# One-core hybrid block with 32 experts: the next expert's rows gathered and transposed inside the gate-up product, 2 MB loads from expert 28 on

### Which function is being tuned?

```python
logits = xt @ w_router + b_router
top_vals, top_idx = lax.top_k(logits, 4)
gates = jax.nn.softmax(top_vals, axis=-1)
...
def expert_block(args):
    toks, e = args
    xb = x_pad[toks]
    h = xb @ w_gate_up[e] + b_gate_up[e]          # 1024 -> 2 * 1024
    gate = jnp.minimum(h[:, :D_EXPERT], 7.0)
    lin = jnp.clip(h[:, D_EXPERT:], -7.0, 7.0)
    glu = gate * jax.nn.sigmoid(1.702 * gate)
    return ((lin + 1.0) * glu) @ w_down[e] + b_down[e]
...
out = jnp.zeros(...).at[tok_buf].add(y * g_buf)
```

### What was edited?

The gather of expert i+1 moves ahead of the third of the four pieces of the gate-up product of expert i, and the transposes of its rows ahead of the fourth. Between gate-up and down only scatter, bias, gates and activation transposes are left. ScalarE copies the gathered rows at once, but the copy of the transposed rows waits until the gate-up product has been read to its end (`h_done`), since it overwrites the operand of that product. The sigmoid comes behind that copy. Expert 28 is loaded in six pieces of 2 MB in place of three of 4 MB.

```diff
-    FIRST_DOUBLE, LAST_DOUBLE, BEFORE_LAST = 6, N_EXPERTS - 4, N_EXPERTS - 2
+    FIRST_DOUBLE, LAST_DOUBLE, BEFORE_LAST = 6, N_EXPERTS - 5, N_EXPERTS - 2
...
-            def rows_turned(item):
-
+            def rows_turned(item, free=False):
+
+                if not free:
+                    act.wait_ge(h_done, item)
                 act.wait_ge(xgT_ps, item + 1)
...
             def until_y(i):
 
+                gathered(i + 1)
+                rows_turned(i + 1)
                 sigmoid_of(i)
-                gathered(i + 1)
                 act_turned(i, ACT_T, BY)
-                rows_turned(i + 1)
...
             def gather(item):
 
                 pe.wait_ge(p_ready, item + 1)
+                if not (isinstance(item, int) and item == 0):
+                    pe.wait_ge(pgT_sb, item)
...
             def turn_rows(item):
 
                 pe.wait_ge(xg_sb, item + 1)
-                if not (isinstance(item, int) and item == 0):
-                    pe.wait_ge(pgT_sb, item + 1)
...
-            def gate_up(i, landed, first=False):
+            def gate_up(i, landed, first=False, between={}):
 
                 pe.wait_ge(xgT_sb, i + 1)
                 for j in range(GU_LOADS):
+                    between.get(j, lambda: None)()
                     w = landed(j)
...
+            def next_rows(i):
+
+                return {2: lambda: gather(i + 1), 3: lambda: turn_rows(i + 1)}
+
             def until_act_turned(i, extra=False):
 
-                gather(i + 1)
                 scatter_previous(i)
...
-                pe.wait_ge(xg_sb, i + 2)
+                pe.wait_ge(xgT_sb, i + 2)
                 gates_out(i)
                 act_turned(i, BY)
-                turn_rows(i + 1)
...
-                gate_up(i, landed, first=(at == 0))
+                gate_up(i, landed, first=(at == 0), between=next_rows(i))
...
-                gate_up(a, lambda j: landed(j))
+                gate_up(a, lambda j: landed(j), between=next_rows(a))
```

More of the change, by code:

```diff
@@ L801, in first_of @@
                 gathered(item)
-                rows_turned(item)
+                rows_turned(item, free=True)
             first_of(0)
```

### What does the profiler show before the change?

The page is one execution under the profiler, slowest core; times in us unless marked ns, Lnnn a source line. Parts: engine busy times, 40 slices in busy tenths (PEclk is TensorE's granted clock), DMA queues, the critical chain, the costliest instruction groups (busy, mean ns, idle before and its releaser), DMA issues.

```text
span 1234.5 us, 12954 instructions
## 1 busy us (share of the span) xinstructions
PE 1195.1 (97%) x5278; PEld 515.6 (42%) x5278; DVE 343.9 (28%) x747; ACT 214.1 (17%) x385; POOL 1.8 (0%) x8
## 2 busy tenths in 40 slices
PE   9999999999999999999999998999999999999996
PEld 6778655444433333333333333333333333333332
DVE  1347677877411111111111111111112111111112
ACT  3230122201311112111111111111111111111102
POOL 0000000000000000000000000000000000000000
PEclk9999999999999999999999999999999999999999
DMA  9834232367999999999999999999999999999995
GB/s 375 340 118 173 110 143 105 145 272 318 334 414 428 428 432 428 435 428 432 433 430 433 429 434 431 433 431 430 433 430 433 433 431 432 427 436 424 427 428 209
DMA packets 26374, 453.28 MB, mean 367 GB/s; under 512 B 4256, under 2 KB 4640, under 8 KB 7776
## 3 DMA queue, kind: packets, MB, share of 16 engines
q1 hardware_dynamic: 23184, 448.74, 85.9%
q10 hardware_dynamic: 3152, 3.99, 1.0%
HBM read 451.67 MB, written 1.05 MB: 367 GB/s over the span
## 4 chain that ended last, share of the span: by engine, by line
PE 70%; DMA 28%; DVE 1%; issue 0%; ACT 0%; DVEq 0%; SPq 0%; ACTq 0%
DMA places<-in_w_gate_up 24%; PE bank L1211 20%; PE bank L1236 13%; PE bank L1022 11%; PE bank L887 7%; PE bank L1171 4%; DMA places<-in_w_down 3%; PE bank L1152 3%; PE bank L1180 2%; PE bank L922 2%; PE bank L1163 1%; PE bank L899 1%; PE bank L881 1%; PE bank L1228 1%; PE bank L1143 1%; PE bank L1071 1%
## 5 line engine op out<-in xcount | busy, mean ns | idle before, releaser
L1211 PE MATMUL bank<-places,mem_lt 128*64 128x512 f32 x2048 | 457.0, 602 | 22.5 <-DMA places<-in_w_gate_up 21.4
L1211 PEld LDWEIGHTS bank<-places,mem_lt 128*64 128x64 f32 x2048 | 147.3, 139 | 325.8 <-issue 286.7
L1236 PE MATMUL bank<-places,roped 128*64 128x512 f32 x960 | 213.0, 595 | 0.5 <-DMA places<-in_w_down 0.5
L1884 DVE TENSOR_SCALAR places<-bank 128x512 f32<-128x512 f32 x32 | 22.1, 692 | 676.0 <-PE bank L1211 676.0
L1236 PEld LDWEIGHTS bank<-places,roped 128*64 128x64 f32 x960 | 66.3, 137 | 124.3 <-issue 120.2
L809 ACT ACTIVATE roped<-places 128x512 f32<-128x512 f32 x32 | 20.2, 630 | 439.9 <-DVE places L1884 439.9
L1171 PE MATMUL bank<-rot_b,misc 64*128 64x512 f32 x264 | 65.6, 615 | 0.7 <-ACT rot_b L819 0.7
L1022 PE MATMUL bank<-places 128*128 128x512 f32 x144 | 64.2, 594 | 0.7 <-ACT places L633 0.7
L1152 PE MATMUL bank<-mem_v,misc 128*64 128x512 f32 x256 | 60.4, 592 | 0.0
L887 PE MATMUL bank<-places 128*128 128x256 f32 x256 | 55.5, 379 | 0.0
L819 ACT ACTIVATE rot_b<-bank 128x512 f32<-128x512 f32 x32 | 19.1, 597 | 205.2 <-PE bank L1236 205.2
(11 more groups left out here) (232 smaller groups left out, 878.8 us busy)
## 6 DMA issues: line engine op xcount, KB each, us to landing
places<-in_w_gate_up SPq DMA_DIRECT2D x46, 4096.0 KB, 37.8
places<-in_w_down SPq DMA_DIRECT2D x23, 4096.0 KB, 38.9
places<-in_w_gate_up SPq DMA_DIRECT2D x36, 2048.0 KB, 16.0
places<-in_w_down SPq DMA_DIRECT2D x14, 2048.0 KB, 14.7
places<-in_w_in SPq DMA_DIRECT2D x10, 2048.0 KB, 7.6
places<-in_w_o_mla SPq DMA_DIRECT2D x2, 2048.0 KB, 10.2
places<-in_w_o_dsa SPq DMA_DIRECT2D x2, 2048.0 KB, 9.5
places<-in_w_out SPq DMA_DIRECT2D x2, 2048.0 KB, 10.7
```

Of the source, the lines that this page charges most:

```text
L1211: ins = nc.tensor.matmul((BG, BL)[n // 2][SLOTS * (n % 2):SLOTS * (n % 2 + 1), :], lhs, w[:, a + n * COLS:a + (n + 1) * COLS], start=False ...
L1236: ins = nc.tensor.matmul(o[SLOTS * n:SLOTS * (n + 1), :], act_t[:, k, SLOTS * h:SLOTS * (h + 1)], w[:, a:a + COLS], start=(h == 0 and k == ...
L1884: nc.vector.tensor_scalar(GC, BG[:, :], SWIGLU_LIMIT, None, ALU.min).then_inc(clipped, 1)
```

### What were the times without the change?

| what | value |
|---|---|
| median of three runs | 1235.44 us (1234.81 to 1235.89) |
| the profiled execution, its own time | 1236.59 us |
| its span | 1234.5 us |
| TensorE matmul busy | 1195.1 us (97% of the span) |
| HBM read | 451.67 MB |
| largest queue, share of 16 DMA engines | 85.9% |

### What happened to the run time?

Slower: a run takes 4.2% more time than it did.

The changed kernel takes 1289.61 us (median of three runs, 1285.54 to 1291.38) against 1235.44 us: ratio 1.0425, 95% interval 1.041 to 1.044. It is 54 us slower. The profiled execution took 1291.38 us, its span is 1289.3 us.

A forecast was written before the change was run, and what follows sets the result against it. The prediction took the stream of weights to bound the time, ending with the last landing plus a fixed tail. It summed 1235.4 + 0.7 (later stream) + 0.1 (not itemised) = 1236.2 us, range 1234.3 to 1238.3.

The forecast's parts named there:

- The two latencies show as 0.7 us of waiting: Between the transposes and the down product: VectorE's activation and ScalarE's copy of it, no longer covered, add some 0.7 us.
- its base: TensorE's time for an expert before the change: 126 matmuls, at 144 in 30 us, put at 26.3 us.
- The clock: At the last pieces: TensorE idles, its clock falls behind 1214 us, last products take 2 us longer, 1238.3 us; slower 0.15.
- Still 2.2 us under the stream: In the steady part: TensorE's 27.0 us an expert stay 2.2 us below the 29.2 us its weights take, hiding the waiting.
- the forecast 27.0 us: TensorE's time for an expert in the changed kernel, with the new waiting of some 0.7 us, about 27.0 us.
- gathering inside the gate-up product: In the steady part: gather and row transposes moved there fill waits for weights, but any gain is hidden under the stream.
- the smaller pieces of expert 28: Near the end: loading expert 28 in smaller pieces is worth 0 to 0.3 us.
- The stream does shift at the start: At 352 us: expert 0's down product frees a place about 0.7 us later, which shifts the whole stream of weights.

### Why was the prediction wrong?

**The main cause.** In the new order the sigmoid comes behind ScalarE's copies, so it is no longer the first activation of the loop's body. Its table, loaded ahead of time before, is now loaded behind the copy of the transposed rows, which waits for the end of the gate-up product. These 1.28 us stand on the chain from the gate-up product to the down product, and the gather of 1.9 us that could have covered them has been moved away. With the sigmoid's table loaded early by one tiny sigmoid, and all else as changed, the kernel took 1238.71 us instead of 1289.61: this is 51 of the 54 us. With the same late table load in the kernel before, where the gather still covers it, it took 1236.17 us. So the late load alone costs nothing that could be measured, the moved gather and transposes alone cost 2.9 us, and the two together cost 54.

**"The two latencies show as 0.7 us of waiting": too small, as one term was left out.** The forecast put VectorE's activation and ScalarE's copy of it together at 0.7 us of waiting. The copy alone shows 0.69 us; the activation would have been in time, but the sigmoid's table load in front of it was not in the sum. The page before listed it (30 of 1283 ns at the sigmoid's line), and it cost nothing only because of where it stood. It added a wait of 0.94 us, and an expert costs 28.9 us at the full clock, not 27.0. Without the load in that place it costs 27.7 and that wait is gone, so the forecast was 0.7 us short even there. That part comes from its base: 144 matmuls in 30 us and 126 an expert gave 26.3 us, but in the trace before two scatters lie 26.94 us apart (30 us is not a whole number of experts). (The gather and the row transposes were put at 1.8 and 0.65 us; the rows show 1.89 and 0.72.) The Trainium skill ("ScalarE activation tables: per-element evaluation and per-set limits", What a function is on this engine) gives 1283 ns for a change of set, and the trace agrees. Its section Table sets in the compiler and the runtime says that loads are placed per block by the greedy longest run; the trace does not show one run over this body. One load an expert had served the sigmoid and all copies in the old order, but in the new order there are two, one at the copy that now opens the body and one at the sigmoid. Why the leading copy does not share the sigmoid's load stays open.

**The clock: named as the other side, but sized and placed wrongly.** The forecast looked for it at the very end, for 2 us. It fell in the middle of the experts: after waits of 0.94 and 0.69 us in one expert the 32 down matmuls took 8.78 us, not 7.09, partly at the lower of the two levels (a granted clock of 0.50, 1.2 GHz and not 2.4), in 19 of 30 experts, about 32 us in the profiled execution. With the same waits filled with useless transposes the down product took 7.09 us and the kernel 1259.18 us. One wait of 0.69 us an expert did not lower it (mean clock 0.998). The Trainium skill ("TensorE: Matmul & The Clock Gate", A second HAM failure mode: psum-queue depth-cycling) tells of a kernel whose clock swings because TensorE idles shortly between groups of matmuls; the trace agrees in those 19 experts, while in 11 with the same waits the clock stayed up.

**"Still 2.2 us under the stream": the wrong comparison.** The forecast set TensorE's time for an expert against the 29.2 us its weights take. But loads run ahead of TensorE by up to ten places before it begins its first expert at about 328 us, and it must finish all 32 behind them. Without stalls the kernel ends some 5 to 7 us behind 328 us + 32 * p, where p is the time of an expert; by this estimate it passes 1234.5 us when p is over about 28.1 us. The margin over the forecast 27.0 us was 1.1 us an expert, not 2.2, and the 28.9 us of the changed kernel are past it, though they are under 29.2. With transposes added to the kernel before until an expert took 28.70 us, less than its weights, it took 1254.62 us and its chain of waits was 97% TensorE.

**The account.** Copy wait and what comes with it, 26.94 to 27.7 us an expert: 2.9 us of time, from a slower stream in the first 150 us. With useless transposes in the kernel before that brought an expert to 27.83 us, it took 1238.68 us as well. Late table load, 27.7 to 28.9 us: 20.5 us (1238.7 to 1259.2), as TensorE now bounds the kernel. The clock, to 30.6 us in 19 of 30 experts: 30.4 us (1259.2 to 1289.6). What came out as forecast: gathering inside the gate-up product brings nothing while the stream bounds the end, and the smaller pieces of expert 28 do nothing (alone they gave 1235.81 us). The stream does shift at the start, by about the forecast 0.7 us at first: with the table loaded early the load that is issued when expert 0's down product ends comes at 356.07 instead of 355.43 us. But it goes on losing, and the last down product begins 2.1 us later.

### What carries over to other kernels?

When activations are put in another order, look at what stands first in the loop's body, and find each table load in the timeline: one that cost nothing because it ran in an idle stretch may come to stand behind a dependence. A tiny activation of the right function at the head of the body holds it in place. And before a group of work is moved away from a latency it covers, add up that chain with all its instructions, and measure the margin from start to end of the kernel, not by one stage's rates: here loads had run ahead before the first expert, and the allowance was about 28.1 us an expert and not the stream's own 29.2.

### What did the runs show that was not expected?

- Two waits of 0.94 and 0.69 us within 2.4 us lowered the clock for part of the following matmuls (8.78 instead of 7.09 us) in 19 of 30 experts; 0.69 us alone, or 0.40 and 0.36 us with transposes between them, did not. In the other 11 experts, seven of them in a row from 649 to 851 us and three at the end, the same waits did not either, and why is open. One of them in the changed kernel (the last line has the granted clock, 1.00, behind the busy times):

```profile
653.05 0.75 PE L1231 MATMUL bank<-cst 128*128 128x128 f32 x4 [0.95 <-DVE cst L1894]
654.49 7.09 PE L1239 MATMUL bank<-places,roped 128*64 128x512 f32 x32 [0.69 <-ACT roped L816]
```

```profile
654.00:662.00 8.00, 7.51 (x36) 2.64 (x38) 0.37 (x3) 0.81 (x2) 0.00 (x0) 1.00 1.00 430
```

- The stream was slower while TensorE's cost per expert was higher, even under the bound: 420, 413 and 411 GB/s from 330 to 480 us at 26.94, 27.7 and 27.83 us an expert, with a DMA share of 0.98 to 1.00. From 480 us on all three moved 427 to 432 GB/s. Why it moves less at nearly the same share is open; the median time from issue to landing of the 4 MB loads of gate-up weights fell from 37.8 to 29.8 us with the table loaded early, which would fit fewer loads waiting in the queue.
